# Reordering the opening of an attention round: first scores between quarters of a projection, the first softplus at once, the normed heads later

## The edit

The scores of a round come between quarters of projection 5 (in round 0 between parts of projection 6), and projections 6 and 7 come ahead of the transposes of the normed differential head of the round before. ScalarE saves all four score blocks and makes the first logarithm before that head's mean squares. VectorE rotates the queries and makes the first softplus before it evicts unit 6, norms the head after unit 6, and rotates the keys in two pieces, the last after the second softplus. At the start of the kernel the eviction of unit 3 moves ahead of the split of the memory, and that of unit 4 ahead of the second angle.

```diff
--- before.py
+++ after.py
@@ -677,11 +677,11 @@
             def w_parts(slot, k, n=P):
                 return [w[:, slot, k * n:(k + 1) * n] for w in (w_hi, w_lo)]
 
-            def project(i, u, half=None):
+            def project(i, u, half=None, part_=None):
 
                 seg = UNITS[u]
                 out = PROJ[u % 2]
-                ks = range(KD) if half is None else range(half * KD // 2, (half + 1) * KD // 2)
+                ks = range(*part_) if part_ else range(KD) if half is None else range(half * KD // 2, (half + 1) * KD // 2)
 
                 pe.wait_ge(unit_used, i * NU + u + 1)
                 if seg in TURNED:
@@ -843,13 +843,28 @@
                                 [o_hi[b][:, k], o_lo[b][:, k]], start=(k == 0), stop=(k == ROUNDS - 1))
                 mm.then_inc(branch_done, 1)
 
-            def first_scores(i):
+            def opening(i):
 
                 z_blocks(i, 0)
                 project(i, 4)
-                project(i, 5, 0)
-                z_blocks(i, 1)
-                project(i, 5, 1)
+                if isinstance(i, int) and i == 0:
+                    project(i, 5)
+                    z_blocks(i, 1)
+                    project(i, 6, part_=(0, 2))
+                    z_blocks(i, 2)
+                    project(i, 6, part_=(2, 4))
+                    z_blocks(i, 3)
+                    project(i, 6, part_=(4, KD))
+                else:
+                    project(i, 5, part_=(0, 2))
+                    z_blocks(i, 1)
+                    project(i, 5, part_=(2, 4))
+                    z_blocks(i, 2)
+                    project(i, 5, part_=(4, 6))
+                    z_blocks(i, 3)
+                    project(i, 5, part_=(6, KD))
+                    project(i, 6)
+                project(i, 7)
 
             def softmax_part(i, ahead):
 
@@ -880,7 +895,7 @@
                     weigh_mx(i, NT - 1)
                 weigh_df(i, NT - 1)
                 if ahead:
-                    first_scores(i + 1)
+                    opening(i + 1)
                 else:
                     weigh_mx(i, NT - 1)
                     fill(NT - 1, 1)
@@ -895,11 +910,6 @@
 
             def stick_part(i):
 
-                z_blocks(i, 2)
-                project(i, 6, 0)
-                z_blocks(i, 3)
-                project(i, 6, 1)
-                project(i, 7)
                 stick_block(i, 0, 0)
                 stick_block(i, 0, 1)
                 project(i, 8)
@@ -918,7 +928,7 @@
                 project(0, u)
             pe.wait_ge(const_loaded, 16 * CONST_LOADS)
             pe.wait_ge(sums_ready, 1)
-            first_scores(0)
+            opening(0)
             with pe.Fori(0, ROUNDS - 1) as i:
                 stick_part(i)
                 softmax_part(i, True)
@@ -1161,9 +1171,6 @@
                                accum_out=expsum[:, c:c + 1]).then_inc(score_used, 1)
 
             def round_(i, ahead):
-                for kb in range(1, NT):
-                    save_z(i, kb)
-                softlog(i, 0)
                 softlog(i, 1)
                 round_df(i, 0)
                 round_df(i, 1)
@@ -1182,9 +1189,11 @@
                     act.activation(mx_p[t % 2], mx_p[t % 2], ACT.Copy,
                                    scale=exprec[:, 3 * t + 2:3 * t + 3]).then_inc(mx_probs_ready, 1)
                 if ahead:
-                    save_z(i + 1, 0)
-
-                act.activation(ln_warm[:, :], one, ACT.Ln)
+                    for kb in range(NT):
+                        save_z(i + 1, kb)
+                    softlog(i + 1, 0)
+                else:
+                    act.activation(ln_warm[:, :], one, ACT.Ln)
                 act.wait_ge(df_out_done, i * NT + NT)
                 for t in range(NT):
                     ins = act.activation(df_sq[:, t * P:(t + 1) * P], SUM[:, t * P:(t + 1) * P], ACT.Square,
@@ -1205,11 +1214,13 @@
             act.sem_inc(score_used, 2)
             act.sem_inc(z_copied, 2)
             act.wait_ge(memT_split, 1)
-            save_z(0, 0)
+            for kb in range(NT):
+                save_z(0, kb)
             act.wait_ge(angle_ready, 2)
             act.activation(rope_cos, rope_k, ACT.Sin).then_inc(sines_ready, 1)
             act.wait_ge(lam_ready, 1)
             act.activation(lam_e[:, :], lam_s[:, :], ACT.Exp).then_inc(lam_exp, 1)
+            softlog(0, 0)
             with act.Fori(0, ROUNDS - 1) as i:
                 steps.enter(i, 4 + 2)
                 round_(i, True)
@@ -1462,13 +1473,15 @@
             rest_of_turn(0)
             unit(0, 2)
 
+            unit(0, 3)
+
             dve.wait_ge(memT_loaded, 16)
             dve.tensor_copy(memTs[0], memT_raw).then_inc(memT_rounded, 1)
             dve.wait_ge(memT_rounded, 1)
             dve.tensor_tensor(memTs[1], memT_raw, memTs[0].bitcast(F32), ALU.subtract).then_inc(memT_split, 1)
             dve.wait_ge(memT_split, 1)
+            unit(0, 4)
             whole_turns(1)
-            unit(0, 3)
 
             def add_z(i, a, kb):
 
@@ -1477,9 +1490,6 @@
                 c = slice(OFF[kb], OFF[kb] + WIDTH[kb])
                 dve.tensor_tensor(sb_aT[a][:, c], sb_aT[a][:, c], SCORE[n % 2][:, 0:WIDTH[kb]],
                                   ALU.add).then_inc(sum_added, 1)
-
-            def first_scores(i):
-                unit(i, 4)
 
             def add_softplus(i, a):
                 dve.wait_ge(softlog_ready, i * 2 + a + 1)
@@ -1517,25 +1527,35 @@
                 dve.wait_ge(turned, i * (2 * NT + 1) + 2 * t + 2)
                 dve.tensor_copy(mx_pT, TURN[1][:, 0:M]).then_inc(turned_copied, 1)
 
-            def stick_part(i):
-                evicted(i, DFQ)
-                unit(i, 5)
-                swap_halves(0)
+            def norm_heads(i):
+
+                dve.wait_ge(rms_ready, i + 1)
+                dve.tensor_tensor(df_on.rearrange("p (t d) -> p t d", t=NT),
+                                  SUM[:, :].rearrange("p (t d) -> p t d", t=NT),
+                                  df_rms[:, :].unsqueeze(2).to_broadcast([P, NT, P]), ALU.mult).then_inc(normed_ready, 1)
+
+            def opening(i, normed=None):
                 add_turned(0)
-                evicted(i, DFK)
-                unit(i, 6)
-                swap_halves(1)
-                add_turned(1)
+                if normed is not None:
+                    unit(i, 5)
                 add_softplus(i, 0)
                 round_softplus(0)
                 rest_of_softplus(0)
+                evicted(i, DFK)
+                unit(i, 6)
+                if normed is not None:
+                    norm_heads(normed)
+                swap_halves(1)
                 unit(i, 7)
+
+            def stick_part(i):
+                add_softplus(i, 1)
                 add_z(i, 0, 0)
                 add_z(i, 0, 1)
-                add_softplus(i, 1)
                 unit(i, 8)
                 round_softplus(1)
                 rest_of_softplus(1)
+                add_turned(1)
                 unit(i, 9)
                 add_z(i, 0, 2)
                 add_z(i, 0, 3)
@@ -1570,13 +1590,14 @@
                 if not ahead:
                     dve.wait_ge(mx_out_used, ROUNDS + 1)
                     split_last(0, 2)
-                fill(3)
-                dve.wait_ge(rms_ready, i + 1)
-                dve.tensor_tensor(df_on.rearrange("p (t d) -> p t d", t=NT),
-                                  SUM[:, :].rearrange("p (t d) -> p t d", t=NT),
-                                  df_rms[:, :].unsqueeze(2).to_broadcast([P, NT, P]), ALU.mult).then_inc(normed_ready, 1)
                 if ahead:
-                    first_scores(i + 1)
+                    unit(i + 1, 3)
+                    evicted(i + 1, DFQ)
+                    unit(i + 1, 4)
+                    swap_halves(0)
+                    opening(i + 1, i)
+                else:
+                    norm_heads(i)
                 dve.wait_ge(turned, (i + 1) * (2 * NT + 1))
                 dve.tensor_scalar(o_branch[:, 1, at_round(i), :], TURN[0][:, :].rearrange("p (o t) -> p o t", o=1),
                                   df_g8[:, :], None, ALU.mult).then_inc(turned_copied, 1)
@@ -1599,12 +1620,15 @@
             then(dve.tensor_tensor(lam_pr[:, :, :], lam_in[:, 0:4:2, :], lam_in[:, 1:4:2, :], ALU.mult))
             dve.tensor_reduce(lam_s[:, :], lam_pr[:, :, :], AX_X, ALU.add).then_inc(lam_ready, 1)
             then(dve.tensor_scalar(df_g8[:, :], df_g[:, :], 1.0 - LAMBDA_INIT, None, ALU.mult))
-            first_scores(0)
-            dve.wait_ge(sines_ready, 2)
-            then(dve.tensor_scalar(rope_sin, rope_sin, rope_sign, None, ALU.mult))
+            unit(0, 5)
+            evicted(0, DFQ)
             dve.wait_ge(lam_exp, 1)
             then(dve.scalar_tensor_tensor(neg_lam[:, :], lam_e[:, 1:2], -LAMBDA_INIT, lam_e[:, 0:1],
                                           ALU.add, ALU.subtract))
+            dve.wait_ge(sines_ready, 2)
```

(3 more changed lines are left out.)

## The computation

```python
proj = h @ w_in[l]                      # q, k, v of three mixers
# stick-breaking attention, 8 heads of 64
z = einsum('bhqd,bhkd->bhqk', q_blk, k) * scale
log_beta = log_sigmoid(z)
log_one_minus = where(causal, log_sigmoid(-z), 0.0)
rest = cumsum(log_one_minus, reverse=True) - log_one_minus
a = where(causal, exp(log_beta + rest), 0.0)
o_sb = einsum('bhqk,bhkd->bhqd', a, v)
# differential attention, 4 heads, q and k turned by a partial rotary
p = softmax(where(causal_or_own, s, -inf))
o_df = einsum('bhqk,bhkd->bhqd', p[:, :, 0] - lam * p[:, :, 1], v)
o_df = o_df * rsqrt(mean(square(o_df)) + eps) * df_norm_g * (1 - lambda_init)
# memory attention, 4 heads; then
merged = gates_0 * (o_sb @ w_sb) + gates_1 * (o_df @ w_df) + gates_2 * (o_mx @ w_mx)
x = layer_norm(alpha * x + merged @ w_out)
x = layer_norm(alpha * x + peer_ffn(x))
```

## Where the time went without the edit

| | us |
|---|---|
| median of three runs | 1929.5 |
| the profiled execution, its own time | 1928.12 |
| its span | 1926.1 |
| TensorE busy | 1644.0 (85%) |
| VectorE busy | 1281.7 (67%) |
| ScalarE busy | 518.7 (27%) |
| GpSimd busy | 878.0 (46%) |

### Its profile

How to read it: one execution, slowest core, us unless ns; L and a number is a source line. 1 busy time by engine, 2 the same in 40 slices (tenths; PEclk the granted TensorE clock), 3 DMA queues, 4 the chain that set the end, 5 groups by cost and what they waited for, 6 DMA issues and landing times.

```text
span 1926.1 us, 18088 instructions
## 1 busy us (share of the span) xinstructions
PE 1644.0 (85%) x5264; PEld 909.2 (47%) x5264; DVE 1281.7 (67%) x3065; ACT 518.7 (27%) x1292; POOL 878.0 (46%) x718
## 2 busy tenths in 40 slices
PE   7898898899998898887888788889789878887776
PEld 5686776688886543333333333333333333333322
DVE  7656656623347777676776676677677776777767
ACT  3443525311112232222222222222222222222222
POOL 3444345677766444434434433443444344334341
PEclk9898999999999999999999999999989999999999
DMA  5111111233335999999999999999999999999995
GB/s 211 55 56 58 61 54 47 85 115 120 121 138 231 421 423 423 422 423 422 423 423 422 423 422 424 418 423 423 415 413 423 422 421 419 411 423 413 419 414 239
DMA packets 94252, 602.99 MB, mean 313 GB/s; under 512 B 10720, under 2 KB 12128, under 8 KB 27232
## 3 DMA queue, kind: packets, MB, share of 16 engines
q0 software_dynamic: 73728, 536.90, 67.0%
q1 hardware_dynamic: 20448, 65.21, 9.5%
HBM read 599.97 MB, written 2.10 MB: 313 GB/s over the span
## 4 chain that ended last, share of the span: by engine, by line
DMA 43%; PE 39%; DVE 11%; issue 5%; ACT 2%; POOL 1%; SPq 0%; DVEq 0%; POOLq 0%
DMA region_a<-in_uv,ids 31%; PE bank L1076 11%; PE bank L673 7%; DMA rows_m<-in_uv,ids 6%; PE bank L674 6%; PE bank L675 6%; DMA rows_x<-in_uv,ids 5%; DVE region_a L1874 2%; PE bank L1047 2%; PE bank L745 1%; PE bank L717 1%; ACT region_b L1312 1%; POOL region_a L591 1%; DVE softplus_lo L1492 1%; PE bank L975 1%
## 5 line engine op out<-in xcount | busy, mean ns | idle before, releaser
L1076 PE MATMUL bank<-region_a,region_b 128*128 128x512 f32 x1360 | 650.1, 617 | 137.0 <-ACT region_b L1312 136.7
L591 POOL DMA_INDIRECT region_a<-in_uv,ids x340 | 356.4, 1048 | 496.9 <-PE bank L1076 419.5
L1874 DVE CUSTOM_DVE_ANT_0 region_a<-region_a,oT 128x1024 f32<-128x1024 f32 x340 | 416.2, 1226 | 228.5 <-DMA region_a<-in_uv,ids 227.7
L1076 PEld LDWEIGHTS bank<-region_a,region_b 128*128 128x128 f32 x1360 | 253.4, 194 | 506.0 <-issue 261.6
L1312 ACT ACTIVATE region_b<-const,act_w 128x128 f32<-128x128 f32 x510 | 176.8, 394 | 815.5 <-DVE act_w L1809 815.5
L1076 PE MATMUL bank<-rows_x,region_b 128*128 128x512 f32 x344 | 171.8, 635 | 46.5 <-ACT region_b L1312 46.5
L1076 PE MATMUL bank<-rows_m,region_b 128*128 128x512 f32 x344 | 170.3, 631 | 28.6 <-ACT region_b L1312 28.4
L536 POOL TENSOR_SCALAR w_hi<-region_a 128x1024 fp32r<-128x1024 f32 x63 | 76.6, 1216 | 231.8 <-PE bank L675 188.0
L673 PE MATMUL bank<-xT_hi,w_hi 128*128 128x512 f32 x416 | 170.0, 409 | 13.9 <-DVE region_a L1377 6.7
L675 PE MATMUL bank<-xT_hi,w_lo 128*128 128x512 f32 x416 | 164.6, 396 | 0.0
L674 PE MATMUL bank<-xT_lo,w_hi 128*128 128x512 f32 x416 | 164.5, 395 | 0.0
(11 more groups left out here) (255 smaller groups left out, 2113.9 us busy)
## 6 DMA issues: line engine op xcount, KB each, us to landing
region_a<-in_w_mix SPq DMA_DIRECT2D x35, 512.0 KB, 3.2
region_a<-in_w_gate SPq DMA_DIRECT2D x24, 512.0 KB, 5.9
region_b<-in_w_query SPq DMA_DIRECT2D x8, 1024.0 KB, 9.0
region_a<-in_w_out SPq DMA_DIRECT2D x15, 512.0 KB, 3.3
region_b<-in_w_br SPq DMA_DIRECT2D x24, 256.0 KB, 2.7
region_a<-in_uv,ids POOLq DMA_INDIRECT x340, 18.2
region_b<-in_xT SPq DMA_DIRECT2D x8, 256.0 KB, 5.4
region_a<-in_x SPq DMA_DIRECT2D x2, 1024.0 KB, 7.2
```

Of the source, the lines that this page charges most:

```text
L591: pool.indirect_dma_start(row_slot(n), None, uv_d, bass.IndirectOffsetOnAxis(ap=ids[:, t, e:e + 1], axis=0)).then_inc(row_loaded[n % RING] ...
L1076: mm = pe.matmul(VSUM[t % 2][c][:, :], diag[:, n % RING, :], row_slot(n)[:, D + c * 512:D + (c + 1) * 512], start=(e == 0), stop=(e == TOP ...
L1874: ins = dve.tensor_tensor_reduce(row_slot(n)[:, 0:D], row_slot(n)[:, 0:D], x1[:, t, :], 1.0, 0.0, ALU.mult, ALU.add, hid[:, t, e:e + 1])
```

## Measured

New time over old: 0.9972, so close to no change.

The changed kernel takes 1924.14 us (median; 1921.33 to 1925.18) against 1929.39 us: ratio 0.9972, 95% interval 0.9962 to 0.9981. That is faster by 5.3 us, where 1912 us (1904 to 1922) was forecast. The profiled execution took 1923.67 us with a span of 1921.7 us.

What follows compares the result with a forecast made beforehand. TensorE ends last in the four rounds, about the first 376 us, its large idle time being the wait for the first softplus. Three rounds at 4 us plus 6 us in round 0 gave 18 us: 1912 us, range 1904 to 1922.

Steps and rivals of the forecast that it cites:

- The first softplus would be ready by itself 12.2 us after the last scores: Each round: ScalarE 5.6 plus VectorE 6.6 us, beside 12.8 us of TensorE work; 5.5 of the 6.9 us wait gained.
- The rotation, the second softplus and the turned addition ahead of the later sums give back 1.5 to 2 us: VectorE, each round: this work now precedes the later sums, so the second head's blocks wait some 1.5 to 2 us.
- Three rounds at 4 us each: The net gain left in each of three rounds after the give-back: about 4 us, entering the sum as 3 x 4.
- 6 us in round 0 and the start: Gain from two TensorE waits, fourth eviction no longer behind the memory's split, VectorE nearly full in round 0: 6 us.
- Nothing later takes it back: Stages after the rounds: they only start earlier, so the 18 us sum is kept whole.
- The strongest way to a slower kernel: VectorE waits for the logarithm, evictions 6 and 7 queue, late second softplus holds second-head blocks: 1.5 us net loss a round, 1935 us.

## Looking back

### Why the gain came out at 5 us where 18 were forecast

**Main cause.** The change took away TensorE's wait for the first softplus, 6.9 us in a round, and a wait of 6.0 us appeared ahead of the second head's blocks, because GpSimd's splits of the next weights (each block into a high and a low part) now run beside VectorE's second softplus (three instructions) and turned addition (two, `add_turned`). These five instructions took 5.2 us in round 1 of the kernel before and 11.3 us after. With GpSimd made to wait until the first head's sums are added, and nothing else altered, they took 5.2 us, the wait 0.95 us, and the changed kernel 1897.6 us instead of 1924.1: the splits cost it 26.5 us. The same hold in the kernel before brought only 9.6 us (1919.9). So some 17 us of that cost came with the change, and with the splits held in both kernels the reordering is worth 22.3 us.

**How the wait moved.** GpSimd splits a block when TensorE has used the one in that slot. Before, TensorE's wait also held back projection 9 and with it the next split, and the second softplus ran in GpSimd's pause of 9.75 us. Without the wait the projection ends 12 us earlier, at 147.8 instead of 159.9 in round 1 (2.5 us of it are the earlier start of the round), and splits run at 148.1 to 152.2 and 152.6 to 157.1, across VectorE's list from 149 to 158. The old wait had sheltered VectorE.

**Step by step.**
- *The first softplus would be ready by itself 12.2 us after the last scores, with 1 to 1.5 us of wait left, 5.5 us gained.* Right in mechanism, and too cautious in rounds 1 to 3: no such wait was left there. The projections behind the scores cover the chain of logarithm and softplus. VectorE's part of it was put at 6.6 us, from rows in which a split had stretched it (the last instruction took 3.51 us); after the change it took 4.6 us, and the softplus was done 2.5 us before TensorE came to it.
- *The rotation, the second softplus and the turned addition ahead of the later sums give back 1.5 to 2 us.* This is the step that failed. The wait was 6.0 us. The forecast gave the second softplus and the addition no duration of their own and did not ask what GpSimd would do beside them: at their old place, in GpSimd's pauses, they had taken 3.8 and 1.4 us, at the new place 7.1 and 4.2. The one duration that it named, 2.9 us for the rotation, was itself a stretched one: after the change that instruction took 0.9 us. The profile of the kernel before had the last instruction of the softplus at 3.51 and at 1.49 us in one round, which was the sign that its price depends on what runs beside it.
- *Three rounds at 4 us each.* Measured: 0.4, 0.2 and, for the last round with its end, 1.7 us.
- *6 us in round 0 and the start.* The next round began 2.5 us earlier. The eviction of unit 3 did come early, at 32.7 instead of 39.9 us, and the 6.7 us wait on it went. But VectorE was full, as forecast, and stretched too: the sign of the sines took 2.74 us (0.48 before) and the first instruction of the first softplus 3.63 us (1.48 before), both beside splits, and the first softplus was waited for 8.2 us.
- *Nothing later takes it back.* Nearly so: the rounds ended 4.7 us earlier, the span 4.4. With GpSimd held it was 31.1 and 28.9, so 2.2 us went again behind the rounds.
- *The strongest way to a slower kernel, the late second softplus holding all second-head blocks at a loss of 1.5 us a round.* This was the right place, but the rounds did not lose: the second head's blocks waited 6.0 us where 6.9 us were won. The reason, the splits, was not in it. Its other half, evictions held up by the wait for the logarithm, did not show: VectorE waited 3.4 us for it in round 1, and TensorE for no eviction behind it longer than 0.3 us.

**What a wait costs beyond itself.** After each long wait TensorE's granted clock stood at 0.50 (1.2 of 2.4 GHz): from 151.9 to 156.4 us in round 1 before, from 158.4 to 162.3 after, where the 14 matmuls of two blocks took 4.1 us instead of the 2.0 us at full clock. So a moved wait moves this price with it, and 7.9 us of a round came back when the splits were held: 5.7 us of waits, and the rest is about what those 14 matmuls had lost to the clock. With the turned addition moved behind the sums instead, the idle time of this stretch fell from 6.9 us in two pieces to 5.1 us in four, but the clock stood at half for about 9 us, and the kernel took 1923.3 us, no gain.

**The place of the turned addition.** Put back behind the second rotation, with GpSimd free, it brought the kernel to 1909.3 us. That looks like a price of place, but with GpSimd held the same move was worth 3.9 us (1893.8 against 1897.6, intervals overlapping). The old place helps mainly because a short wait of TensorE (2.7 us) then delays the split beyond the second softplus. Of the 3.9 us the traces show 2.1 us, TensorE's last waits for the first head's sums, which the move took away; whether the rest is real stays open.

**The rule behind it.** The stretched instructions of the second softplus and the addition, which begin within a split, end 1.35 us (1280 elements) or 0.55 us (512) after the split's instruction does, which is their own length less a little. Where VectorE began first, in the kernel with the turned addition back at its old place, it took its 1.49 us and GpSimd 2.07 instead of 1.05. An eviction out of a PSUM bank, begun at 139.63 inside a split (138.46 to 141.99), took its usual 0.68 us. The Trainium skill's page "SBUF — State Buffer", section "Who interferes with whom", states that a VectorE instruction with two inputs in SBUF, the engines' on-chip memory, contends with a GpSimd instruction that reads SBUF, that whoever issues first has the shared ports for the whole instruction, and that the other blocks fully. The traces agree, with the numbers just given.

### What to carry to other kernels

When a wait is removed, list what the waiting engine's progress releases elsewhere: here it released GpSimd's splits, which then fell on the next link of the chain. Where VectorE and GpSimd both work on SBUF, price a moved VectorE instruction by its stretched duration as well as its free one, and look for two durations of the same instruction in the profile. Work on GpSimd with slack can be held by one semaphore until the critical VectorE stretch is over; here the next weights, split as late as that, still came in time: TensorE's list of waits in that run has none for a split.

### What was not expected of the hardware

- The stretch is a block, not a slowdown: 0.69 us becomes 2.7 and 1.49 becomes 3.5, by how much of the GpSimd instruction is left, and it goes to whichever engine began second (GpSimd's 1.05 us became 2.07).
- Less idle time on TensorE can cost as much: four waits of 5.1 us in all left its clock at 0.50 for about 9 us, one wait of 6.0 us for about 4, and one of only 2.7 us, with the turned addition back at its old place, at 0.51 for 3.3.
